# Tokens of expert pairs by indirect transfer, and v's blocks first in the gated MLP, in a four-layer diffusion backbone

## The chip, the core and the metric

The kernel runs on one core of a Trainium2 chip: TensorE (PE; its weight loads are PEld), VectorE (DVE), ScalarE (ACT), GpSimd (POOL) and SyncE (SP), fed by 16 DMA engines. The metric is device time of one execution in microseconds, the median of the runs. The profile is of one execution; a line L1004 is line 1004 of the kernel before.

## What is computed

One inference step of a trunk of four layers, all in float32, over 256 tokens (128 context, 128 latent) of width 1024. Each layer has its own token mixer and then a mixture of experts (MoE); each sub-layer is RMSNorm, a modulation by the conditioning, the sub-layer, and a gated residual add. Two pieces matter here. The third mixer is a gated MLP:

```python
uv = jax.nn.gelu(h @ w_in)                       # 256 x 4096
u, v = uv[..., :GMLP_DFF], uv[..., GMLP_DFF:]
v = rmsnorm(v, g_v)                              # over all 2048 columns of v
v = einsum('gpq,bnqgc->bnpgc', w_s, v) + b_s     # 8 groups, 128 x 128 each
return (u * v) @ w_out
```

The MoE routes each token to 2 of 16 experts, each a gated MLP of width 512:

```python
act = silu(t @ w_gate) * (t @ w_up)              # of the chosen experts
out = sum over chosen experts of weight * (act @ w_down)
```

## The kernel before, in words

All engine programs are written out by hand and tied by semaphores. SP alone loads weights, in blocks of 2048 KB, into seven rooms: four of the `ring`, two in the `arena`, and one made of `gate` and `acc` that is loaded as two halves (L433). The list `ISSUE` fixes the order of the loads; a load waits until the block that used its room before has been multiplied (`slot_done`, in `room_free`). PE's `arrive(k)` waits for a block.

**MoE.** Every expert's weights are read, two experts (a pair) at a time, x = 0 to 7. An expert has 64 slots for tokens, so a pair works on 128 rows. Per pair six blocks arrive: G.0, G.1 (gate), U.0, U.1 (up), D.0, D.1 (down). After the routing, ACT writes the normed tokens as rows into `xn` (two tiles of 128 rows, `tok_ev`). VectorE makes `onehot` (which token stands in which slot) and `onehot_w` (the same with the routing weight) for a pair (`build_onehot`). PE's order for a pair is: `gate_product(x)` and `up_product(x)` (L1004), `down_product(x-1)` (L1039), `act_transposes(x)` (L1024), `gather(x+1)` (L986: tokens times `onehot`, 16 products of 128 columns, which turn and choose the rows in one step; then two transposes of `onehot_w` at L991), and `scatter(x-1)` (L1055: back to the tokens, by `ghT`). ACT evicts the gathered tokens to `xg` and the turned map to `ghT` (L1347, L1349), and `scatter` waits for the evictions of `xg`. VectorE multiplies gate and up (L1737) and adds the results to the residual stream `hid` (L1746, L1750). A matmul on float32 stands in the trace as two records, a transpose as one.

**Third mixer** (layer 2 of 0 to 3). Eight blocks I0 to I7 of `w_in`: I0 to I3 make u in channel-major form (`dense_chan`, L582), I4 to I7 make v in token-major form (`dense_tok`, L589). ACT applies gelu from four PSUM banks in turn. Then ACT squares and sums v (L1237) and takes the root (L1242), VectorE scales v (L1611), PE mixes each of eight groups by a 128 x 128 matrix (L830), VectorE adds the bias and multiplies by u (L1618, L1622, semaphore `sp_ev`), and PE maps back with blocks O0 to O3 (L589 in `out_proj`). O0 and O2 use the first half of the channels, groups 0 to 3, and O1 and O3 the second.

Of the kernel before, what the change touches and what calls it, by code (L numbers as in the profile page):

```python
# [23 lines left out]
P = 128  # L24
# [34 lines left out]
EARLY = 3  # L59

# [7 lines left out]
def mixed(n, mains, lead=()):  # L68
# [11 lines left out]
    mixed(2, [f"I{j}" for j in range(8)]) + [f"O{j}" for j in range(4)] + ada_names(3, (0,)),  # L80
# [76 lines left out]
def build(nc, a, o):  # L157

    ctx = ExitStack()
    with ctx:  # L160
# [34 lines left out]
        spilt = sb("spilt", [P, E + 1])  # L195
        ovi = ctx.enter_context(nc.sbuf_tensor("ovi", [P, 1], mybir.dt.int32))
# [14 lines left out]
        onehot = carve(2048, S, P)  # L211
        onehot_w = carve(2304, S, P)
# [109 lines left out]
        onehot_ready, gt_mm, gt_ev = sem("onehot_ready"), sem("gt_mm"), sem("gt_ev")  # L322
        xg_mm, xg_ev = sem("xg_mm"), sem("xg_ev")
# [134 lines left out]
        def _(pool):  # L458
# [97 lines left out]
            for e in range(2):  # L556
                pool.wait_ge(st_out[e], 32 * SG // 2)
            pool.wait_ge(seg_ready, 2 * S * SG)
            gate_spread(DEPTH - 1, 1)
# [14 lines left out]
        def _(pe):  # L574
# [29 lines left out]
            def out_proj(n, src, halves):  # L604

                for j in range(2):
                    for kk in range(halves):
                        k = AT[n, f"O{j * halves + kk}"]
                        arrive(k)
                        for s in range(S):  # L610
# [77 lines left out]
            for n, l in enumerate(LAYERS):  # L688
# [118 lines left out]
                elif l == 2:  # L807
                    for j in range(8):
                        k = AT[n, f"I{j}"]
                        arrive(k)  # L810
                        for x in range(2):
                            u = 2 * j + x
# [8 lines left out]
                        ada_after(n, j)  # L821
                    pe.wait_ge(small_in[2], 32)
                    pe.wait_ge(vn_ready, S)
                    for g in range(SG):
                        if g >= 4:
                            pe.wait_ge(sp_ev, g - 3)
                        for ci in range(2):
# [5 lines left out]
                    pe.wait_ge(sp_ev, SG)  # L833
# [143 lines left out]
                def gather(x):  # L977

                    G = PAIRS * n + x
                    pe.wait_ge(onehot_ready, G + 1)  # L980
                    for t in range(2):
                        pe.wait_ge(xg_ev, 2 * G)
                        for cc in range(4):
                            c = 4 * t + cc
                            for s in range(S):
                                last = nc.tensor.matmul(bank(4 + t, 4, P)[:, cc, :], xn[:, s, c * P:(c + 1) * P], onehot[:, s, :],  # L986
                                                        start=(s == 0), stop=(s == 1))
                        last.then_inc(xg_mm, 1)
                    pe.wait_ge(gt_ev, G)
                    for s in range(S):  # L990
                        last = nc.tensor.transpose(bank(3, S, P)[:, s, :], onehot_w[:, s, :], mat("ident"))  # L991
# [129 lines left out]
        def _(act):  # L1121
# [57 lines left out]
            for n, l in enumerate(LAYERS):  # L1179
# [693 lines left out]
```

## Time and profile before

| | us |
|---|---|
| median of three runs | 1901.43 (1901.33 to 1902.21) |
| the profiled execution | 1897.69 |
| its span, first to last instruction | 1895.9 |
| PE busy | 1768.6 (93%) |
| VectorE busy | 526.8 (28%) |
| ScalarE busy | 361.9 (19%) |
| share of 16 DMA engines' time: SP's queue, GpSimd's queue | 76.1%, 4.5% |

The page gives busy time by engine, then the span in 40 slices of 47.4 us with a digit per slice for each engine's busy share, for TensorE's granted clock and for the DMA engines, and the GB/s that they moved. A chain of waits is followed back from the last instruction; most of it is PE. A busy TensorE is not one at its peak, and a busy share over the whole span hides that the stages have different limits.

### The profile page before, as it was taken

Reading aid. Unit: us, or ns where it says so; the run is one execution under the profiler, and the core shown is the slowest. Engines: PE = TensorE matmul, PEld = TensorE weight load, DVE = VectorE, ACT = ScalarE, POOL = GpSimd, SP = SyncE. Lnnn points to the kernel's source line nnn. Section 1 sums busy time; section 2 is a strip of 40 time slices with the busy share of each in tenths; the row PEclk is TensorE's granted clock in tenths of the full one; section 3 lists DMA queues with packets and bytes.
Section 4 is the critical chain, followed back from the end, with each engine's and each line's share of the span. In section 5 each row is a group of like instructions: output and inputs, shape, how many; then the busy total and the mean of one; then the engine's idle time right before and its main releaser. Section 6 shows DMA issues by size and latency. Waiting matters only on the chain.

```text
span 1895.9 us, 20913 instructions
## 1 busy us (share of the span) xinstructions
PE 1768.6 (93%) x8794; PEld 939.6 (50%) x8794; DVE 526.8 (28%) x1149; ACT 361.9 (19%) x669; POOL 101.8 (5%) x171
## 2 busy tenths in 40 slices
PE   5999999899999999999889999999999979899995
PEld 2454344376554343366345444337785654544341
DVE  1131121310530221310032122224346871312123
ACT  2031111110421011121102111013224631211111
POOL 1000000000000000000000000000005730000000
PEclk9989999999899999999989999999999979799998
DMA  9999999997379999897436999989844735399991
GB/s 385 368 380 429 427 429 428 393 352 275 101 311 382 429 428 429 335 360 292 172 134 264 382 428 429 429 335 335 327 141 150 217 122 222 149 429 427 429 428 78
DMA packets 92850, 614.10 MB, mean 324 GB/s; under 512 B 7504, under 2 KB 7728, under 8 KB 51408
## 3 DMA queue, kind: packets, MB, share of 16 engines
q1 hardware_dynamic: 85584, 585.36, 76.1%
q0 software_dynamic: 7168, 27.33, 4.5%
q8 instruction: 74, 1.21, 0.3%
q14 instruction: 24, 0.20, 0.0%
HBM read 608.34 MB, written 4.33 MB: 323 GB/s over the span
## 4 chain that ended last, share of the span: by engine, by line
PE 86%; DVE 5%; DMA 3%; ACT 3%; issue 2%; POOL 0%; SPq 0%; DVEq 0%; ACTq 0%; POOLq 0%
PE psum L1004 23%; PE psum L589 15%; PE psum L582 12%; PE psum L1039 12%; PE psum L986 6%; PE psum L1055 6%; PE psum L632 4%; DMA ring<-in_ada_w 3%; PE psum L955 1%; PE psum L911 1%; PE psum L1024 1%; ACT arena L1347 1%; DVE arena L1682 1%; PE psum L673 1%; PE psum L655 1%
## 5 line engine op out<-in xcount | busy, mean ns | idle before, releaser
L1004 PE MATMUL psum<-ring,arena 128*64 128x512 f32 x1152 | 342.9, 594 | 0.0
L582 PE MATMUL psum<-at,ring 128*128 128x256 f32 x1024 | 224.4, 380 | 0.0
L582 PEld LDWEIGHTS psum<-at,ring 128*128 128x128 f32 x1024 | 193.5, 190 | 30.3 <-issue 2.9
L1004 PE MATMUL psum<-arena 128*64 128x512 f32 x608 | 190.0, 594 | 0.0
L1004 PEld LDWEIGHTS psum<-ring,arena 128*64 128x64 f32 x1152 | 107.9, 137 | 165.2 <-issue 165.2
L1746 DVE TENSOR_TENSOR outtmp<-psum,gate 128x512 f32<-128x512 f32 x128 | 87.7, 686 | 345.0 <-PE psum L1055 345.0
L1039 PE MATMUL psum<-ring,arena 128*64 128x512 f32 x624 | 183.1, 593 | 0.0
L589 PE MATMUL psum<-ring,at 128*128 128x512 f32 (+1 forms) x416 | 171.5, 569 | 0.4 <-DVE at L1600 0.4
L1055 PE MATMUL psum<-arena 128*128 128x512 f32 x256 | 117.6, 602 | 25.0 <-ACT arena L1347 14.3
L589 PE MATMUL psum<-ring,arena 128*128 128x512 f32 x288 | 127.3, 604 | 6.4 <-DVE arena L1622 5.7
L1737 DVE TENSOR_TENSOR arena<-arena,psum 128x512 f32<-128x512 f32 x32 | 34.0, 1064 | 356.7 <-PE psum L1004 356.7
L986 PE MATMUL psum<-arena,xn 128*128 128x128 f32 x1024 | 123.4, 280 | 3.7 <-issue 3.7
L986 PEld LDWEIGHTS psum<-arena,xn 128*128 128x128 f32 x1024 | 120.0, 196 | 7.2 <-issue 7.2
L589 PEld LDWEIGHTS psum<-ring,at 128*128 128x128 f32 x416 | 75.5, 190 | 85.7 <-issue 84.2
L1354 ACT ACTIVATE arena<-psum 128x1024 f32<-128x1024 f32 x32 | 32.7, 1023 | 411.6 <-PE psum L1039 411.6
L1039 PEld LDWEIGHTS psum<-ring,arena 128*64 128x64 f32 x624 | 58.1, 137 | 92.1 <-issue 92.1
L1004 PEld LDWEIGHTS psum<-arena 128*64 128x64 f32 x608 | 59.1, 137 | 87.0 <-issue 87.0
L632 PE MATMUL psum<-ring,condT 128*32 128x512 f32 x688 | 89.5, 654 | 11.0 <-DMA ring<-in_ada_w 10.4
L589 PEld LDWEIGHTS psum<-ring,arena 128*128 128x128 f32 x288 | 55.7, 194 | 76.5 <-issue 69.7
L1039 PE MATMUL psum<-arena 128*64 128x512 f32 x272 | 91.5, 592 | 0.0
L1750 DVE TENSOR_TENSOR hid<-hid,outtmp 128x512 f32<-128x512 f32 x128 | 88.6, 692 | 4.4
L1055 PEld LDWEIGHTS psum<-arena 128*128 128x128 f32 x256 | 46.0, 189 | 80.3 <-issue 66.7
(248 smaller groups left out, 1610.9 us busy)
## 6 DMA issues: line engine op xcount, KB each, us to landing
ring<-in_ada_w SPq DMA_DIRECT2D x43, 2048.0 KB, 10.0
ring<-in_moe_w_down SPq DMA_DIRECT2D x39, 2048.0 KB, 17.2
ring<-in_moe_w_up SPq DMA_DIRECT2D x38, 2048.0 KB, 13.9
ring<-in_moe_w_gate SPq DMA_DIRECT2D x34, 2048.0 KB, 15.7
arena<-in_moe_w_gate SPq DMA_DIRECT2D x22, 2048.0 KB, 12.3
arena<-in_moe_w_down SPq DMA_DIRECT2D x17, 2048.0 KB, 15.8
arena<-in_moe_w_up SPq DMA_DIRECT2D x16, 2048.0 KB, 14.5
ring<-in_ssd_w_in SPq DMA_DIRECT2D x12, 2048.0 KB, 9.9
```

The lines of the kernel that those rows point to most:

```text
L582: last = nc.tensor.matmul(dst, slot(k)[:, c, m * P:(m + 1) * P], src[:, c, :], start=(c == 0), stop=(c == nk - 1))
L589: last = nc.tensor.matmul(dst, src[:, c0 + c, s * P:(s + 1) * P], slot(k)[:, wc0 + c, 0:cols], start=(start and c == 0), stop=(stop and c ...
L632: last = nc.tensor.matmul(ps[7][32 * g:32 * g + 32, :], condp[:, 2 * q + c, :], slot_rows(k)[:, c, g * SLOT_COLS:(g + 1) * SLOT_COLS], sta ...
L655: last = nc.tensor.matmul(turned[:, g0:g1, m, :], adarow[r0:r1, m * P:(m + 1) * P], chosen, start=True, stop=True)
L986: last = nc.tensor.matmul(bank(4 + t, 4, P)[:, cc, :], xn[:, s, c * P:(c + 1) * P], onehot[:, s, :], start=(s == 0), stop=(s == 1))
L1004: last = nc.tensor.matmul(ps[b][e * CAP:(e + 1) * CAP, :], rows, slot_half(k + e, 4, h)[:, c, :], start=(h == 0 and c == 0), stop=(h == 1 ...
L1039: last = nc.tensor.matmul(ps[6 + j][e * CAP:(e + 1) * CAP, :], actT[:, 2 * h + c, e * CAP:(e + 1) * CAP], slot_half(k + e, 2, h)[:, c, j * ...
L1055: nc.tensor.matmul(ps[row_bank(x, i)][:, :], ghT[:, x % 3, s * P:(s + 1) * P], ysb[:, x % 2, j * SLOT_COLS:(j + 1) * SLOT_COLS], start=Tru ...
L1354: A(ysb[:, x % 2, :].rearrange("p (j n) -> p j n", j=2), psum[:, 6:8, :], ACT.Copy).then_inc(y_ev, 1)
L1737: V.tensor_tensor(actv[:, 0, :].rearrange("p (c q) -> p q c", c=FF // P), turned(sgl[:, 0, :]), turned(ps[1]), ALU.mult)\
L1746: V.tensor_tensor(outtmp[:, j, :], ps[row_bank(x, i)][:, :], gate[:, 1, s, cols], ALU.mult).then_inc(out_scaled, 1)
L1750: last = V.tensor_tensor(hid[:, s, cols], hid[:, s, cols], outtmp[:, j, :], ALU.add)
```

## The change

It has two parts. In the **MoE**, only pair 0 still gathers with `onehot` products (`gather_first`). For pairs 1 to 7 the token rows come by an indirect transfer: GpSimd stores the normed tokens to memory once per layer (`xrows`, 256 rows of 4 KB), and for each pair reads 128 of these rows back into one of the two tiles of `xn`, by row numbers in `idx`. PE makes the row numbers (`prepare`: two products of `onehot` with the token numbers `tokid`, one column, behind the two transposes of `onehot_w`), VectorE copies them out as integers (`prepared`), and PE turns the rows that arrived with eight transposes (`turned_rows`). `onehot` and `onehot_w` get two buffers, `prepare(x+2)` stands behind `scatter(x-1)`, and the eviction of `ghT` moves from ACT to VectorE. The weight loads and their order in the MoE stay. In the **third mixer** the blocks run in the order I4 to I7, I0 to I3; ACT's squares and roots follow the eighth half block; a group's product waits for the bank that gelu must have left; and the map back waits for four groups ahead of O0 and for eight ahead of O1, and no longer for all eight ahead of O0.

```diff
+V_FIRST = (4, 5, 6, 7, 0, 1, 2, 3)
...
-    mixed(2, [f"I{j}" for j in range(8)]) + [f"O{j}" for j in range(4)] + ada_names(3, (0,)),
+    mixed(2, [f"I{j}" for j in V_FIRST]) + [f"O{j}" for j in range(4)] + ada_names(3, (0,)),
...
+        tokid = sb("tokid", [P, S])
+        idx = ctx.enter_context(nc.sbuf_tensor("idx", [P, PAIRS], mybir.dt.int32))
+        xrows = [nc.dram_tensor(f"xrows{i}", (T, D), FP32, kind="Internal").ap() for i in range(DEPTH)]
...
-        onehot = carve(2048, S, P)
-        onehot_w = carve(2304, S, P)
+        onehot = [carve(2048, S, P), carve(6912, S, P)]
+        onehot_w = [carve(2304, S, P), carve(7168, S, P)]
...
-            for e in range(2):
-                pool.wait_ge(st_out[e], 32 * SG // 2)
-            pool.wait_ge(seg_ready, 2 * S * SG)
-            gate_spread(DEPTH - 1, 1)
+                if l == 3:
+                    for e in range(2):
+                        pool.wait_ge(st_out[e], 32 * SG // 2)
+                    pool.wait_ge(seg_ready, 2 * S * SG)
+                    gate_spread(n, 1)
+                pool.wait_ge(tok_ev, 4 * (n + 1))
+                pool.dma_start(xrows[n].rearrange("(s p) c -> p s c", p=P), xn[:, :, :]).then_inc(xn_saved, 16)
+                pool.wait_ge(xn_saved, 16 * (n + 1))
+                for x in range(1, PAIRS):
+                    pool.wait_ge(idx_ready, LAST * n + x)
+                    pool.wait_ge(xg_mm, 2 * (PAIRS * n + max(1, x - 1)))
+                    pool.indirect_dma_start(xn[:, x % 2, :], None, xrows[n], bass.IndirectOffsetOnAxis(idx[:, x:x + 1], 0))\
+                        .then_inc(rows_in, 16)
...
+                        if n == 2:
+                            pe.wait_ge(sp_ev, SG // 2 * (kk + 1))
...
                 elif l == 2:
-                    for j in range(8):
+                    for i, j in enumerate(V_FIRST):
                         k = AT[n, f"I{j}"]
                         arrive(k)
                         for x in range(2):
-                            u = 2 * j + x
+                            u = 2 * i + x
...
-                        ada_after(n, j)
+                        ada_after(n, i)
...
                     for g in range(SG):
                         if g >= 4:
                             pe.wait_ge(sp_ev, g - 3)
+                        else:
+                            pe.wait_ge(m_ev, 13 + g)
...
-                    pe.wait_ge(sp_ev, SG)
                     out_proj(n, uT, 2)
...
+                def turned_rows(x):
+
+                    G = PAIRS * n + x
+                    pe.wait_ge(rows_in, 16 * (LAST * n + x))
+                    pe.wait_ge(xg_ev, 2 * G)
+                    for t in range(2):
+                        for cc in range(4):
+                            c = 4 * t + cc
+                            last = nc.tensor.transpose(bank(4 + t, 4, P)[:, cc, :], xn[:, x % 2, c * P:(c + 1) * P], mat("ident"))
+                        last.then_inc(xg_mm, 1)
+
+                def prepare(x):
+
+                    G = PAIRS * n + x
+                    pe.wait_ge(onehot_ready, G + 1)
                     pe.wait_ge(gt_ev, G)
                     for s in range(S):
-                        last = nc.tensor.transpose(bank(3, S, P)[:, s, :], onehot_w[:, s, :], mat("ident"))
+                        last = nc.tensor.transpose(bank(3, S, P)[:, s, :], onehot_w[x % 2][:, s, :], mat("ident"))
+                    if x:
+                        for s in range(S):
+                            last = nc.tensor.matmul(ps[3][:, T:T + 1], onehot[x % 2][:, s, :], tokid[:, s:s + 1], start=(s == 0), stop=(s == 1))
                     last.then_inc(gt_mm, 1)
...
                 pe.wait_ge(tok_ev, 4 * (n + 1))
-                gather(0)
+                gather_first()
+                prepare(0)
                 if n < 3:
                     pe.wait_ge(mod_ready, 3 * (n + 1) + 1)
                 for x in range(PAIRS):
                     gate_product(x)
+                    if x == 0:
+                        prepare(1)
                     up_product(x)
                     if x:
                         down_product(x - 1)
                     else:
-                        gather(1)
+                        turned_rows(1)
                     act_transposes(x)
                     if 0 < x < LAST:
-                        gather(x + 1)
+                        turned_rows(x + 1)
                     if x:
                         scatter(x - 1)
+                    if x + 2 < PAIRS:
+                        prepare(x + 2)
...
-                        j, x = divmod(u, 2)
+                        i, x = divmod(u, 2)
+                        j = V_FIRST[i]
...
                         if x:
-                            late_evicted(n, j)
...
+                            late_evicted(n, i)
+                        if u == 7:
+                            act.wait_ge(m_ev, 8)
+                            for s in range(S):
+                                A(acc[:, :, :].rearrange("p a b -> p (a b)"), vg[:, s, :], ACT.Square,
+                                  accum_out=stat[:, 6 + s:7 + s]).then_inc(vsq, 1)
+                                act.wait_ge(vsq, s + 1)
+                            for s in range(S):
+                                act.wait_ge(vvar, s + 1)
+                                A(stat[:, 10 + s:11 + s], stat[:, 8 + s:9 + s], ACT.Sqrt).then_inc(vrstd, 1)
...
-                    act.wait_ge(gt_mm, G + 1)
-                    A(ghT[:, x % 3, :], ps[3][:, 0:T], ACT.Copy).then_inc(gt_ev, 1)
...
-                if G:
-                    dve.wait_ge(xg_mm, 2 * G)
-                    dve.wait_ge(gt_mm, G)
+                if x == 2:
+                    dve.wait_ge(xg_mm, 2 * (PAIRS * n + 1))
+                if G > 1:
+                    dve.wait_ge(gt_mm, G - 1)
...
+            def prepared(n, x):
+
+                dve.wait_ge(gt_mm, PAIRS * n + x + 1)
+                if x:
+                    V.tensor_copy(idx[:, x:x + 1], ps[3][:, T:T + 1]).then_inc(idx_ready, 1)
+                V.tensor_copy(ghT[:, x % 3, :], ps[3][:, 0:T]).then_inc(gt_ev, 1)
...
                 dve.wait_ge(gate_in, 16 * (2 * n + 2))
                 build_onehot(n, 1)
+                prepared(n, 0)
                 for x in range(PAIRS):
+                    if x == 0:
+                        prepared(n, 1)
+                    if x + 2 < PAIRS:
+                        build_onehot(n, x + 2)
                     activated(x)
                     if x:
                         for i in range(4):
                             add_rows(x - 1, i)
                     if x + 2 < PAIRS:
-                        build_onehot(n, x + 2)
+                        prepared(n, x + 2)
```

PE's order in the MoE of layer 0, from the down products of pair 0 on; `arena` holds activations, `xn` the token rows. Before:

```order
L1039 MATMUL psum<-ring,arena 64x512 x16
L1024 MATMUL psum<-mats,arena 128x128 x4
L986 MATMUL psum<-arena,xn 128x128 x16
L991 MATMUL psum<-mats,arena 128x128 x2
L1055 MATMUL psum<-arena 128x512 x4
```

and now:

```order
L1075 MATMUL psum<-ring,arena 64x512 x16
L1060 MATMUL psum<-mats,arena 128x128 x4
L1015 MATMUL psum<-mats,xn 128x128 x8
L1091 MATMUL psum<-arena 128x512 x4
L1024 MATMUL psum<-mats,arena 128x128 x2
L1027 MATMUL psum<-tokid,arena 128x1 x2
```

Sixteen products became eight transposes of `xn`, and the map's two transposes (L991, now L1024) moved behind the scatter together with two index products (L1027).

PE's order in the third mixer, from its third block on; `at` is the normed input, L632 (now L648) and L655 (L671) belong to the next modulation. Before:

```order
L582 MATMUL psum<-at,ring 128x256 x32
L632 MATMUL psum<-ring,condT 32x512 x16
L640 MATMUL psum<-biasT,mats 32x128 x16
L582 MATMUL psum<-at,ring 128x256 x32
L655 MATMUL psum<-mats,adarow 128x2x2 x4
L589 MATMUL psum<-ring,at 128x512 x64
L830 MATMUL psum<-arena 128x128 x32
L589 MATMUL psum<-ring,arena 128x512 x64
```

and now:

```order
L603 MATMUL psum<-ring,at 128x512 x16
L648 MATMUL psum<-ring,condT 32x512 x16
L656 MATMUL psum<-biasT,mats 32x128 x16
L603 MATMUL psum<-ring,at 128x512 x16
L671 MATMUL psum<-mats,adarow 128x2x2 x4
L596 MATMUL psum<-at,ring 128x256 x128
L848 MATMUL psum<-arena 128x128 x32
L603 MATMUL psum<-ring,arena 128x512 x64
```

The rows with `ring,at` (v) stood last and are now first; the group products (L830, now L848) follow u's blocks (L582, now L596), and the map back behind them is the same.

GpSimd's order from the second gate spread of layer 0 into layer 1. Before:

```order
L467 DMA gate<-gate_rows 128x2048
L465 DMA gate_rows<-gaterow 2x512 x2
L467 DMA gate<-gate_rows 128x2048
L485 DMA arena<-in_rpb_band 128x2048
L486 DMA arena<-in_cache_kT 128x1024
L487 DMA arena<-in_cache_v 128x16x64
L465 DMA gate_rows<-gaterow 2x512 x2
L467 DMA gate<-gate_rows 128x2048
```

and now:

```order
L472 DMA gate<-gate_rows 128x2048
L470 DMA gate_rows<-gaterow 2x512 x2
L472 DMA gate<-gate_rows 128x2048
L567 DMA xrows<-xn 128x2x1024
L572 DMA xn<-xrows,idx 128x1024 x7
L490 DMA arena<-in_rpb_band 128x2048
L491 DMA arena<-in_cache_kT 128x1024
L492 DMA arena<-in_cache_v 128x16x64
```

A store of the rows and seven indirect transfers stand between layer 0's gate rows and layer 1's small loads; the same two rows stand in each layer.

## Rows read from the trace of the kernel before

**Rows 1.** The page: the span, and two of its rows of 40 slices
```profile
span 1895.9 us, 20913 instructions
...
PE   5999999899999999999889999999999979899995
...
DMA  9999999997379999897436999989844735399991
GB/s 385 368 380 429 427 429 428 393 352 275 101 311 382 429 428 429 335 360 292 172 134 264 382 428 429 429 335 335 327 141 150 217 122 222 149 429 427 429 428 78
```
**Rows 2.** The chain of waits in layer 1's MoE: start us, us, what
```profile
618.82 13.88 PE psum L1004 x64
632.70 6.87 PE psum L1039 x32
640.16 3.59 PE psum L986 x32
644.62 3.67 PE psum L1055 x8
648.29 13.88 PE psum L1004 x64
```
**Rows 3.** Windows: stretch, length, busy (x) of PE, PEld, DVE, ACT, POOL, PEclk, DMA share, GB/s
```profile
586.00:773.00 187.00, 183.06 (x916) 80.33 (x916) 42.81 (x67) 23.43 (x40) 0.00 (x0) 1.00 1.00 424
577.30:581.20 3.90, 3.90 (x22) 1.29 (x18) 0.00 (x0) 0.60 (x1) 0.00 (x0) 1.00 0.52 130
808.40:811.70 3.30, 3.30 (x19) 1.60 (x21) 1.68 (x5) 1.92 (x5) 1.11 (x2) 0.50 1.08 403
```
**Rows 4.** SP's issue and landing of D6's last block (layers 0, 1, 3); D6's start, from the chain
```profile
L433 SPq DMA_DIRECT2D acc<-in_moe_w_down x1: 435/435/435, 324.9 to 324.9; - x1
DMA to landing us min/median/max: 16.6/17.7/18.8
347.13 6.89 PE psum L1039 x32
...
L393 SPq DMA_DIRECT2D ring<-in_moe_w_down x1: 328/328/328, 757.5 to 757.5; - x1
DMA to landing us min/median/max: 15.6/15.6/15.6
780.09 6.89 PE psum L1039 x32
...
L393 SPq DMA_DIRECT2D ring<-in_moe_w_down x1: 328/328/328, 1829.8 to 1829.8; - x1
DMA to landing us min/median/max: 16.8/16.8/16.8
1852.48 6.89 PE psum L1039 x32
```
**Rows 5.** Timeline of the third mixer: start us, us, engine, line, op, tiles, shape, [idle before]
```profile
935.80 3.60 PE L589 MATMUL psum<-ring,at 128*128 128x512 f32 x8
948.27 7.23 PE L830 MATMUL psum<-arena 128*128 128x128 f32 x48 [8.88 <-DVE arena L1611]
950.43 0.48 DVE L1618 SCALAR_TENSOR_TENSOR arena<-psum,vecs,arena 128x256 f32<-128x256 f32 x1 [2.31 <-PE psum L830]
957.41 1.16 PE L830 MATMUL psum<-arena 128*128 128x128 f32 x8 [0.55 <-DVE arena L1622]
964.25 5.93 PE L589 MATMUL psum<-ring,arena 128*128 128x512 f32 x8 [5.67 <-DVE arena L1622]
```
**Rows 6.** Timeline of PE in layer 0's MoE: transposes of four and of two tiles
```profile
206.57 0.66 PE L1024 MATMUL psum<-mats,arena 128*128 128x128 f32 x4
210.64 0.38 PE L991 MATMUL psum<-mats,arena 128*128 128x128 f32 x2
```
**Rows 7.** The page's DMA queues: GpSimd's, with packets, MB, share of 16 engines
```profile
q0 software_dynamic: 7168, 27.33, 4.5%
```
**Rows 8.** Timeline of PE behind layer 1's MoE: a gap, then norm transposes
```profile
808.06 1.75 PE L673 MATMUL psum<-mats,xn 128*128 128x128 f32 x8 [1.97 <-DVE xn L1427]
```
**Rows 9.** GpSimd's transfer of 512 KB at 1823 in layer 3's MoE: KB, us to landing
```profile
arena<-in_final_g POOLq DMA_DIRECT2D x1, 512.0 KB, 11.7
```

More of the change, by code:

```diff
@@ L322, in build @@
         onehot_ready, gt_mm, gt_ev = sem("onehot_ready"), sem("gt_mm"), sem("gt_ev")
+        xn_saved, idx_ready, rows_in = sem("xn_saved"), sem("idx_ready"), sem("gathered_rows_in")
         xg_mm, xg_ev = sem("xg_mm"), sem("xg_ev")
@@ L975, in _, with gather_first @@
                     ada_turned(n + 1, 0)
-                def gather(x):
-                    G = PAIRS * n + x
+                def gather_first():
+                    G = PAIRS * n
                     pe.wait_ge(onehot_ready, G + 1)
@@ L985, in gather @@
                             for s in range(S):
-                                last = nc.tensor.matmul(bank(4 + t, 4, P)[:, cc, :], xn[:, s, c * P:(c + 1) * P], onehot[:, s, :],
+                                last = nc.tensor.matmul(bank(4 + t, 4, P)[:, cc, :], xn[:, s, c * P:(c + 1) * P], onehot[0][:, s, :],
                                                         start=(s == 0), stop=(s == 1))
                         last.then_inc(xg_mm, 1)
+                def turned_rows(x):
[10 more added lines that the diff above has]
+                    pe.wait_ge(onehot_ready, G + 1)
                     pe.wait_ge(gt_ev, G)
                     for s in range(S):
-                        last = nc.tensor.transpose(bank(3, S, P)[:, s, :], onehot_w[:, s, :], mat("ident"))
+                        last = nc.tensor.transpose(bank(3, S, P)[:, s, :], onehot_w[x % 2][:, s, :], mat("ident"))
+                    if x:
+                        for s in range(S):
+                            last = nc.tensor.matmul(ps[3][:, T:T + 1], onehot[x % 2][:, s, :], tokid[:, s:s + 1], start=(s == 0), stop=(s == 1))
                     last.then_inc(gt_mm, 1)
@@ L1227, in _ @@
                         else:
-                            act.wait_ge(m_mm, j + 1)
+                            act.wait_ge(m_mm, i + 1)
                         if j < 4:
-                            A(uT[:, 2 * u:2 * u + 2, :], bank(u % 4, 2, T), ACT.Gelu_apprx_tanh).then_inc(m_ev, 1)
+                            A(uT[:, 4 * j + 2 * x:4 * j + 2 * x + 2, :], bank(u % 4, 2, T), ACT.Gelu_apprx_tanh).then_inc(m_ev, 1)
                         else:
@@ L1233, in _ @@
                         if x:
-                            late_evicted(n, j)
-                    act.wait_ge(m_ev, 16)
-                    for s in range(S):
-                        A(acc[:, :, :].rearrange("p a b -> p (a b)"), vg[:, s, :], ACT.Square,
-                          accum_out=stat[:, 6 + s:7 + s]).then_inc(vsq, 1)
-                        act.wait_ge(vsq, s + 1)
-                    for s in range(S):
-                        act.wait_ge(vvar, s + 1)
-                        A(stat[:, 10 + s:11 + s], stat[:, 8 + s:9 + s], ACT.Sqrt).then_inc(vrstd, 1)
+                            late_evicted(n, i)
[8 more added lines that the diff above has]
+                                A(stat[:, 10 + s:11 + s], stat[:, 8 + s:9 + s], ACT.Sqrt).then_inc(vrstd, 1)
                 else:
@@ L1408, in _ @@
             dve.wait_ge(pool_chain, EG)
+            link(V.tensor_reduce(tokid[:, 0:1], mat("t_gt"), AX.X, ALU.add))
+            link(V.tensor_scalar(tokid[:, 1:2], tokid[:, 0:1], float(P), None, ALU.add))
             def root_input(col_in, col_out, width, signal):
@@ L1546, in build_onehot @@
                 slots = mats[:, MAT_AT["iota"], 1:CAP + 1].unsqueeze(1).unsqueeze(1).to_broadcast(shape)
-                link(V.tensor_tensor(heads(onehot[:, :, :]), slots, of_pair(place), ALU.is_equal))
-                V.tensor_tensor(heads(onehot_w[:, :, :]), heads(onehot[:, :, :]), of_pair(w16), ALU.mult).then_inc(onehot_ready, 1)
+                link(V.tensor_tensor(heads(onehot[x % 2]), slots, of_pair(place), ALU.is_equal))
+                V.tensor_tensor(heads(onehot_w[x % 2]), heads(onehot[x % 2]), of_pair(w16), ALU.mult).then_inc(onehot_ready, 1)
+            def prepared(n, x):
[3 more added lines that the diff above has]
+                V.tensor_copy(ghT[:, x % 3, :], ps[3][:, 0:T]).then_inc(gt_ev, 1)
             for n, l in enumerate(LAYERS):
```

## The prediction

> **What bounds the kernel now.** I read the slices first. In the four MoE stretches TensorE is busy in nearly every tenth, and the DMA digits stand at 9 with 427 to 429 GB/s in many of the same slices [rows 1]. So two things are full at once there, and a reader must find out which one has room. The chain of waits shows the pace of one pair of experts: 64 matmul records for gate and up (13.88 us), 32 for down (6.87), 32 for the gather (3.59), 8 for the scatter (3.67), and the next pair starts 648.29 - 618.82 = 29.47 us later [rows 2]. No weight wait stands in that chain, so TensorE sets the pace. But the weights of a pair are six blocks of 2048 KB, 12.58 MB, and in the steady stretch of layer 1 the engines move 424 GB/s at a busy share of 1.00 [rows 3]: 12.58 MB / 0.424 = 29.7 us. TensorE and the transfers run at the same pace, and neither has more than a little room.
>
> How much room is seen where the tightest block lands. The last block that the product D6 needs is issued at 324.9 in layer 0 and lands 18.8 us later, at 343.7; D6 starts at 347.13, so the block is 3.4 us early. In layer 1 it lands at 757.5 + 15.6 = 773.1 against 780.09 (7.0 us early), in layer 3 at 1829.8 + 16.8 = 1846.6 against 1852.48 (5.9 us early) [rows 4]. Of the layers 1 to 3 these are the first and the last; I take their middle, 6.5 us, for layer 2. A TensorE that becomes faster in the MoE runs into the weights after 3 to 7 us per layer. That is the fact on which this forecast rests.
>
> The other place is the third mixer. Its last block's matmuls begin at 935.80 and take 3.60 us, to 939.40; the group products wait 8.88 us for the scaled v and start at 948.27; VectorE starts on them at 950.43, and the map back starts at 964.25, after VectorE's eighth group [rows 5]. From 939.40 to 964.25 the chain holds 24.9 us in which TensorE does little.
>
> **Third mixer.** With v's blocks first, the squares, the root and the scaling of v follow the eighth of sixteen half blocks and lie beside about 55 us of matmuls; ScalarE has four PSUM banks of slack there, and a half block of 16 records takes twice 3.60 us. The group products can start right after the last half block, near 939.5. One group's matmuls take 1.16 us, so VectorE starts near 940.7. Its pace is (964.25 - 950.43) / 8 = 1.73 us per group [rows 5]. The map back now waits for four groups, 940.7 + 4 x 1.73 = 947.6, and stands behind the eighth group's matmuls, which wait for the same fourth group: 948.7. That is 964.25 - 948.7 = 15.5 us earlier. Groups 5 to 8 end near 954.6, beneath the first 14 us of the map back, so the second wait costs nothing. Before, the first eight records of the map back took 5.93 us against 3.60 for eight of the same shape at full clock [rows 5]: 2.3 us lost to half clock. In the new order TensorE is idle about half of the last 4 us ahead of that point; I take half of the loss as saved, 1.1 us, with 0 and 2.3 as ends. All later loads hang on TensorE's releases and move along. **Sum: -16.6 us** (-15.5 to -17.8).
>
> **MoE, TensorE's side.** Per pair the 16 gather products (3.59 us) [rows 2] become eight transposes. Four transposes of this size take 0.66 us [rows 6], so eight take 1.3 at most. The map's two transposes (0.38 us for two) [rows 6] stay, but move behind the scatter, and two index products of one column join them; I count these as two more transposes, 0.4 us, with 0.1 and 0.8 as ends. TensorE's own pace falls by about 3.59 - 1.3 - 0.4 = 1.9 us a pair, over seven pairs more than 11 us a layer. This gain cannot be had, because of the next part.
>
> **MoE, transfers.** Added per layer are a store of the 256 token rows (1.05 MB) and seven indirect transfers of 128 rows of 4 KB (0.524 MB each). The trace has no indirect transfer. Since the engines stand at share 1.00, its least price is its bytes at the rate of that stretch, 0.524 / 0.424 = 1.24 us [rows 3]; nothing below is open while the engines are full. The upper end is the rate of the software queue over the whole run: 27.33 MB in 4.5% of 1895.9 us (85.3 us) [rows 1, 7], that is 320 GB/s and 1.64 us. I take 1.24, since that queue also carried the 4 KB and 64 KB pieces that lower its mean. Seven make 8.7 us a layer; all seven are issued before D6's last block lands (pair 7's at the end of pair 5).
>
> The store costs 1.05 / 0.424 = 2.5 us. In layer 1 the engines run at 130 GB/s from 577.3 to 581.2 [rows 3], room for (424 - 130) x 3.9 = 1.15 MB between the store and the first late block, so it is hidden; I assume the same for layers 2 and 3, where TensorE's router phase leaves the ring full in the same way. In layer 0 the weights follow one another without such a hole once its store is issued, and I charge 2.5 us (0 as the other end).
>
> D6 then starts when its block lands. Layer 0: 8.7 + 2.5 - 3.4 = +7.8. Layer 1: 8.7 - 7.0 = +1.7. Layer 2: 8.7 - 6.5 = +2.2. Layer 3: 8.7 - 5.9 = +2.8. **Sum: +14.5 us.** D7 needs two more blocks, 2 x 2.10 / 0.424 = 9.9 us, and follows D6 by D6's 6.87 us, the scatter's 3.67 [rows 2] and two short waits, so it adds nothing.
>
> The Trainium skill, in DMA: Bandwidth & Descriptors, section Bandwidth, gives 6.15 us of engine time for 1 MB issued from GpSimd, 341 GB/s; by that an estimate for 0.524 MB is 1.54 us, and the total would be 8 us later than the one below, which is the slower rival's side. No row here shows that size alone in a full stretch at such a rate; the mean of the queue lies even lower.
>
> **Two smaller terms.** First, TensorE now stops in front of D products, 29.7 + 1.2 against 29.5 - 1.9, some 3 us a pair. A gap of 1.97 us at 808.06 was followed by 3.3 us at half clock [rows 3, 8], a loss of 1.65 us. Inside the loop such a loss is made up, because TensorE waits anyway; only the one behind D6's wait stays. I count it in two layers of four: +3.3 us (0 to 6.6). Second, the first indirect transfer of a layer is asked for after G0, with only U0 (half of 13.88 us) to hide it. The one 512 KB software transfer in a full stretch took 11.7 us to land [rows 9], so TensorE waits up to 5 us in pair 0. Most of that is taken back from the gather; what is left can free a ring slot late. I take +1 us in all (0 to 6). The same page of the Trainium skill, section Anatomy of one DMA, fits 2.0 us plus bytes at 436 GB/s, 3.2 us for this size; by it this term would be nothing. The row here says 11.7 under load.
>
> The new VectorE work (two small copies a pair) and GpSimd's waits have no one behind them: VectorE idles through gate and up, and GpSimd has nothing else to issue in a MoE but the last norm's weights.
>
> **How the numbers follow.** -16.6 + 14.5 + 3.3 + 1.0 = +2.2 us. The profiled execution took 1897.7 us (span 1895.9) [rows 1], the median of the runs is 1901.4; the terms are small against both, so I add them to the median: **1903.6**. Faster or slower counts from 0.2%, 3.8 us, about what a measurement of this kernel can tell from no change.
>
> **The rivals.**
> - *Forecast*: the transfers give back in the MoE what the mixer gains. 0.45, 1903.6.
> - *A little faster*: the same, but the clock stays up behind every wait, layer 0 hides its store, and the map back starts at full clock: -17.8 + 14.5 - 2.5 = -5.8, 1895.6. Nothing excludes it; three things must go well. 0.14.
> - *The rows travel free*: the weights keep landing as before, and each layer gains its room too: -15.5 - 3.4 - 7.0 - 6.5 - 5.9 = -38, 1863. Share 1.00 speaks against it. 0.06.
> - *Slower, by the price of an indirect transfer*: the engines spend 1.64 us on each, the mean price of their queue, instead of 1.24. 28 x 0.4 = 11.2, and 0.8 for layer 0's store: 1915. It decides from (3.8 - 2.2) / 28 above 1.24 on, that is from 1.30 us. For it: the mean of all software transfers. Against: rows of 4 KB are not small. 0.27.
> - *Slower, by late rows*: twice the 11.7 us. Pair 0 then waits 23.4 - 6.9 = 16.5 us in each layer, of which I take 6 as hidden, the room of the tightest block: 4 x 10.5 = +42, 1945. Against: 11.7 us was measured with the engines full. 0.08.
>
> That gives faster 0.20, same 0.45, slower 0.35. The range 1895 to 1917 leaves out the free rows and the late rows, 0.14.
>
> **What would show it.** In the changed profile the map back should start about 9 to 10 us behind the last half block and the groups' wait be gone. In the MoE, DMA must stay at 9 with some 424 GB/s, gate, up and down keep their durations, D products wait for the ring (a new row under weight waits, 2 to 3 us each from pair 3 on), and a pair take near 30.9 us, though TensorE works less. If pairs run at 28 us, the bound was not the transfers and this forecast is wrong. If first pairs show long waits in front of the transposes, the late rows are the cause.

## The result

The changed kernel takes 1914.3 us (median of five runs, 1911.9 to 1915.3), the kernel before 1901.3: a ratio of 1.0075 (95% interval 1.0058 to 1.0092), so it is slower by about 13 us. The forecast's likeliest time was 1903.6, no change. The time lies inside its range, near the upper end, and where the rival with the dear transfers had put it. The runs below show that it got there for another reason.

The page of the changed kernel, its answers to [rows 1] and [rows 7], the shares of the chain, and three groups of its costliest instructions (busy us, mean ns, idle time before them and who ended it):

```profile
span 1912.5 us, 19900 instructions
...
PE   5998888999998999899999899889999979799894
...
DMA  9999999997279999998357899998844725599992
GB/s 380 367 397 427 426 425 426 415 348 294 91 286 379 427 426 424 419 371 333 132 220 311 364 425 427 427 391 317 304 159 138 232 95 232 211 406 424 428 426 108
...
q0 software_dynamic: 12288, 46.20, 7.0%
...
PE 64%; DMA 26%; DVE 5%; ACT 2%; issue 2%; POOL 0%; SPq 0%; POOLq 0%; DVEq 0%; ACTq 0%
...
L1075 PE MATMUL psum<-ring,arena 128*64 128x512 f32 x624 | 194.0, 624 | 21.1 <-DMA ring<-in_moe_w_down 17.3
...
L1091 PE MATMUL psum<-arena 128*128 128x512 f32 x256 | 117.6, 602 | 40.7 <-ACT arena L1390 31.5
...
L572 POOL DMA_INDIRECT xn<-xrows,idx x28 | 27.3, 974 | 703.8 <-DVE idx L1598 688.1
```

TensorE is now below 9 in several slices of the MoE, while the DMA digit stays at 9 and the rate at 424 to 427 GB/s. A quarter of the chain is DMA, and the down products (L1075) wait 17.3 us for weights: the MoE has gone over from TensorE to the transfers. The scatter (L1091) also waits 31.5 us for the eviction of the next pair's tokens, 1.3 us at each of 24 scatters (14.3 us before): the gather's products and the map's transposes no longer fill that time. Where the weights set the end, this costs nothing.

The two profiled spans differ by 1912.5 - 1895.9 = 16.6 us (the run before that was profiled is one of its faster ones). G, U and D stand for the gate, up and down products, with the pair's number behind them: D6 is the down product of pair 6. Cut at the ends of pair 0's gate product (G0) and of the last down product (D7) of each layer, in us, after minus before:

| stretch | forecast | traces |
|---|---|---|
| start to the last down product of layer 0 | +7.8 | +8.9 |
| from there to pair 0's gate product, layer 1 | 0 | +2.3 |
| MoE of layer 1 from there | +1.7 | +5.5 |
| to pair 0's gate product, layer 2 (third mixer) | -16.6 | -16.5 |
| MoE of layer 2 | +2.2 | +5.7 |
| to pair 0's gate product, layer 3 | 0 | +1.5 |
| MoE of layer 3 | +2.8 | +8.3 |
| rest | 0 | +0.8 |
| clock behind D6, late rows | +3.3, +1.0 | in the rows of the MoE |
| sum | +2.2 | +16.5 |

The mixer's part came out as forecast. The miss is in the MoE of layers 1 to 3: 19.5 us, where the forecast had 6.7 and a good part of the 4.3 us of its two small terms.

The third mixer after (timeline, PE's and VectorE's rows, start us and us), to be held against [rows 5]:

```profile
934.65 21.53 PE L596 MATMUL psum<-at,ring 128*128 128x256 f32 x99
956.02 5.90 PE L848 MATMUL psum<-arena 128*128 128x128 f32 x48
...
957.20 0.48 DVE L1669 SCALAR_TENSOR_TENSOR arena<-psum,vecs,arena 128x256 f32<-128x256 f32 x1 [48.71 <-PE psum L848]
...
964.18 1.16 PE L848 MATMUL psum<-arena 128*128 128x128 f32 x8 [0.55 <-DVE arena L1673]
965.17 20.34 PE L603 MATMUL psum<-ring,arena 128*128 128x512 f32 x47
```

The last block ends at 956.2 and the map back starts at 965.17, 9.0 us later; before it was 24.9. The wait of 8.88 us ahead of the groups is gone. The 47 records of the map back run at 0.43 us each, at full clock from the first (granted clock 1.00 from 965.2 to 985; before, 0.61 over its first eight records).

Pair 0 of layer 1 after (chain of waits; the answers to [rows 2] and [rows 4] in this layer are its last lines):

```profile
591.58 11.76 DMA xn<-xrows,idx
603.34 0.04 issue
603.38 1.97 PE psum L1015 x8
...
607.27 14.00 PE psum L1040 x64
...
774.39 22.10 DMA ring<-in_moe_w_down
796.49 0.14 issue
796.63 7.10 PE psum L1075 x32
```

The rows of pair 1 are asked for at 591.58: pair 0's gate product has ended at 589.4, the row numbers stand at 590.3, and the store that they are read from lands at 591.3. They take 11.8 us. PE's timeline has a gap of 6.25 us before L1015 at 603.38, and the transposes behind it take 1.97 us. At the other end D6 starts 0.14 us behind its block.

### The profile page after: what moved, and what is told of

It is laid out like the page before. It is cut to its first block, busy times and chain, and to the rows that moved or that the text cites. A ratio compares the mean times of both kernels' runs of the same rounds, so it can differ in the third digit from the quotient of the medians.

```text
span 1912.5 us, 19900 instructions
## 1 busy us (share of the span) xinstructions
PE 1728.4 (90%) x8234; PEld 896.2 (47%) x8234; DVE 540.7 (28%) x1211; ACT 351.3 (18%) x639; POOL 132.4 (7%) x203
## 3 DMA queue, kind: packets, MB, share of 16 engines
q0 software_dynamic: 12288, 46.20, 7.0%
## 4 chain that ended last, share of the span: by engine, by line
PE 64%; DMA 26%; DVE 5%; ACT 2%; issue 2%; POOL 0%; SPq 0%; POOLq 0%; DVEq 0%; ACTq 0%
DMA ring<-in_moe_w_down 15%; PE psum L603 15%; PE psum L1075 12%; PE psum L596 12%; PE psum L1040 9%; PE psum L648 4%; DMA acc<-in_moe_w_down 3%; DMA ring<-in_ada_w 3%; DMA xn<-xrows,idx 2%; DMA arena<-in_moe_w_down 2%; PE psum L1091 2%; PE psum L928 1%; PE psum L972 1%; PE psum L1003 1%; ACT arena L1395 1%
## 5 line engine op out<-in xcount | busy, mean ns | idle before, releaser
L1040 PE MATMUL psum<-ring,arena 128*64 128x512 f32 x1152 | 345.2, 596 | 0.0
L596 PE MATMUL psum<-at,ring 128*128 128x256 f32 x1024 | 223.6, 380 | 0.0
L1075 PE MATMUL psum<-ring,arena 128*64 128x512 f32 x624 | 194.0, 624 | 21.1 <-DMA ring<-in_moe_w_down 17.3
L596 PEld LDWEIGHTS psum<-at,ring 128*128 128x128 f32 x1024 | 193.7, 190 | 28.4 <-issue 1.6
L1040 PEld LDWEIGHTS psum<-ring,arena 128*64 128x64 f32 x1152 | 108.1, 138 | 157.1 <-issue 156.9
L1091 PE MATMUL psum<-arena 128*128 128x512 f32 x256 | 117.6, 602 | 40.7 <-ACT arena L1390 31.5
L1075 PEld LDWEIGHTS psum<-ring,arena 128*64 128x64 f32 x624 | 63.3, 143 | 116.3 <-issue 116.2
L648 PE MATMUL psum<-ring,condT 128*32 128x512 f32 x688 | 90.1, 659 | 10.0 <-DMA ring<-in_ada_w 9.3
L1075 PE MATMUL psum<-arena 128*64 128x512 f32 x272 | 93.3, 607 | 3.8 <-DMA arena<-in_moe_w_down 2.7
L1091 PEld LDWEIGHTS psum<-arena 128*128 128x128 f32 x256 | 46.0, 189 | 96.0 <-issue 82.4
L1413 ACT ACTIVATE arena<-psum 128x512 f32<-128x512 f32 x32 | 19.1, 597 | 327.8 <-PE psum L1040 327.8
L572 POOL DMA_INDIRECT xn<-xrows,idx x28 | 27.3, 974 | 703.8 <-DVE idx L1598 688.1
## 6 DMA issues: line engine op xcount, KB each, us to landing
arena<-in_moe_w_gate SPq DMA_DIRECT2D x22, 2048.0 KB, 19.2
```

Of the source, the lines that this page charges most:

```text
L572: pool.indirect_dma_start(xn[:, x % 2, :], None, xrows[n], bass.IndirectOffsetOnAxis(idx[:, x:x + 1], 0))\
L596: last = nc.tensor.matmul(dst, slot(k)[:, c, m * P:(m + 1) * P], src[:, c, :], start=(c == 0), stop=(c == nk - 1))
L648: last = nc.tensor.matmul(ps[7][32 * g:32 * g + 32, :], condp[:, 2 * q + c, :], slot_rows(k)[:, c, g * SLOT_COLS:(g + 1) * SLOT_COLS], sta ...
L1040: last = nc.tensor.matmul(ps[b][e * CAP:(e + 1) * CAP, :], rows, slot_half(k + e, 4, h)[:, c, :], start=(h == 0 and c == 0), stop=(h == 1 ...
L1075: last = nc.tensor.matmul(ps[6 + j][e * CAP:(e + 1) * CAP, :], actT[:, 2 * h + c, e * CAP:(e + 1) * CAP], slot_half(k + e, 2, h)[:, c, j * ...
L1091: nc.tensor.matmul(ps[row_bank(x, i)][:, :], ghT[:, x % 3, s * P:(s + 1) * P], ysb[:, x % 2, j * SLOT_COLS:(j + 1) * SLOT_COLS], start=Tru ...
```

## The experiments

Times are medians; ratios are against the kernel before on the same chip, with their 95% intervals.

**Each part alone.** First, the edits of the diff from `V_FIRST` to the third mixer's ScalarE program, on the kernel before:

```diff
+V_FIRST = (4, 5, 6, 7, 0, 1, 2, 3)
...
-    mixed(2, [f"I{j}" for j in range(8)]) + ...
+    mixed(2, [f"I{j}" for j in V_FIRST]) + ...
```

> The kernel before with the third mixer's part of the change alone (v's blocks first, map back behind half of the groups); the MoE is that of before. The forecast's term is -16.6 us (-15.5 to -17.8): 1901.3 - 16.6 = 1884.7. The traces of before and after put the end of the third mixer 18.2 us closer, which would make 1883. A rival: the MoE of layer 2 gives some of it back, since its loads start at another moment; then less than 14 us would be left.

Measured: 1881.7 us, 0.9908 (0.9891 to 0.9926), -17.8 us. Then the changed kernel without these edits:

```diff
-V_FIRST = (4, 5, 6, 7, 0, 1, 2, 3)
```

> The changed kernel with the third mixer as before, so the indirect transfers alone. The forecast's terms are +14.5 +3.3 +1.0 = +18.8 us: 1920. If the two parts add up, it is the measured +13 plus what the mixer gains, 16.6 to 18.2: +30 to +31, 1932. A rival in which the parts disturb one another (the third mixer's gain is larger or smaller beside the transfers) gives a sum that misses by over 4 us.

Measured: 1929.8 us, 1.0170 (1.0149 to 1.0192), +30.3 us. The parts add up within 2 us (-17.8 + 30.3 = +12.5 against the ratio's +14). So one part is a clear gain, and the loss is that of the indirect transfers: +30, not the +18.8 of the forecast's terms.

**No stop in pair 0.** The changed kernel with pair 1 by products:

```diff
+FIRST_BY_ROWS = {0: 2, 1: 2, 2: 2, 3: 2}
...
-                for x in range(1, PAIRS):
+                for x in range(by_rows, PAIRS):
...
+                    if x < FIRST_BY_ROWS[n]:
+                        products(x)
+                        return
```

> The changed kernel, but pair 1 is gathered by products too, so rows come by transfer for pairs 2 to 7. Theory of the late rows: TensorE no longer stops 5 to 6 us in pair 0, G1's blocks come free on time, the engines lose nothing behind it; that gives back 2 to 3.5 us in each of layers 1 to 3, and one transfer less 1.24 us in each layer: -11 to -15 against after, 1899 to 1903. Theory of the price (an indirect transfer takes 1.64 us of the engines, pair 0's stop costs nothing): only one transfer a layer is saved, 4 x 1.64 = -6.6, 1908.

Measured: 1898.2 us, 1.0004 (0.9989 to 1.0019), about 14 us below the changed kernel. That is what the theory of the late rows gave, and twice what the price theory allows. What the stop costs is seen in the windows behind pair 0, in layer 1. After (stretch, length, busy of PE, PEld, DVE, ACT, POOL, PEclk, DMA share, GB/s):

```profile
603.40:614.40 11.00, 11.00 (x52) 6.33 (x54) 1.31 (x4) 1.79 (x3) 0.97 (x1) 0.81 0.92 390
614.40:617.40 3.00, 3.00 (x18) 0.98 (x14) 0.00 (x0) 0.60 (x1) 0.00 (x0) 1.00 0.71 187
640.00:790.00 150.00, 138.25 (x626) 53.77 (x624) 35.58 (x59) 16.04 (x26) 3.75 (x4) 0.99 1.01 426
```

and the same places with pair 1 by products:

```profile
596.60:608.00 11.40, 11.40 (x75) 6.78 (x75) 2.01 (x5) 1.68 (x3) 1.26 (x1) 1.00 1.00 426
608.00:611.00 3.00, 3.00 (x16) 1.01 (x14) 0.00 (x0) 0.60 (x1) 0.00 (x0) 1.00 1.01 430
```

and before:

```profile
586.00:596.50 10.50, 10.50 (x66) 5.71 (x66) 1.05 (x3) 1.96 (x4) 0.00 (x0) 1.00 1.01 431
596.50:599.50 3.00, 3.00 (x16) 1.01 (x14) 0.00 (x0) 0.60 (x1) 0.00 (x0) 1.00 0.98 421
```

G1 ends 25.0 us behind G0 in the changed kernel, 19.2 with pair 1 by products and 18.3 before. Not all of these 6.7 us are the stop itself: the granted clock is 0.81 over the 11 us behind it, so the same work takes 11 x 0.19 = 2.1 us longer. SP can issue the next block only into G1's room, at 614.45; by then one block is left under way, which lands at 615.6. The engines fall to 187 GB/s for 3 us and stood at 390 in the 11 us ahead. Against 424 that is 3 x 237 / 424 + 11 x 34 / 424 = 1.7 + 0.9 = 2.6 us of transfer time that is lost for good, since the engines then stay full (share 1.01 in the last line of the first view).

**What the transfers take from the engines.** Three kernels separate it. The same transfers into a tile that nothing reads, all pairs by products (each transfer also waits here for the one before it, and D7 for all of them):

```diff
-                    pool.indirect_dma_start(xn[:, x % 2, :], None, ...
+                    pool.indirect_dma_start(at[:, x % 2 * 4:x % 2 * 4 + 4, :]..., None, ...
...
-                            last = nc.tensor.transpose(bank(4 + t, 4, P)[:, cc, :], xn[:, x % 2, ...
+                    gather_first(x)
```

> The changed kernel with the same store and the same 28 indirect transfers, issued at the same points, but into a tile that nothing reads; all pairs are gathered by products as before. What the transfers take from the engines is left, and TensorE never waits for rows. By the forecast's prices (1.24 us each, layer 0's store 2.5): -18.2 + 14.5 = -3.7 against before, 1898. With 1.64 us each: 28 x 0.4 more, +8, 1909. By the theory of late rows this kernel is some 12 to 16 us faster than after; by the theory of the price it is within 5 us of after, 1909 to 1914.

The stores alone, all pairs by products:

```diff
+FIRST_BY_ROWS = {0: 8, 1: 8, 2: 8, 3: 8}
```

> The changed kernel with the four stores of the token rows but no indirect transfer and no row numbers: all pairs are gathered by products, with the map's transposes and its eviction where the changed kernel has them. From the landings of the runs so far the store shifts D6's last block by some 0.7 us in layers 1 to 3 and 4.2 in layer 0 (the forecast: 0 and 2.5). Rooms of 3.4 to 6.9 us cover that but for 0.8 us in layer 0: within 2 us of the run with the mixer's part alone, 1882 to 1884. If the new order of the small steps in itself delays TensorE (it was 4 us a layer slower in the run with unused transfers, index products included), it comes out 8 to 16 us above, 1890 to 1898.

Neither store nor transfer, with the transposes of the changed kernel, which turn rows that nobody chose:

```diff
-                pool.dma_start(xrows[n]...).then_inc(xn_saved, 16)
...
-                    pool.indirect_dma_start(xn[:, x % 2, :], None, xrows[n], ...)
...
-                    pe.wait_ge(rows_in, 16 * (LAST * n + x))
```

> The changed kernel without the store and without the indirect transfers: TensorE turns the token rows that lie in xn, unchosen, for pairs 1 to 7, so the choice of the tokens of these pairs is left out. All of TensorE's saving stays, no byte is added. If the weights' landing was the next bound, as the forecast has it, D6 starts when its block lands: 3.1 us earlier in layer 0 and some 6.6, 6.3 and 5.5 us in layers 1 to 3, -21.5 in all, and with the third mixer's -17.8 about 1860. If TensorE set the pace of the MoE alone, seven pairs of 1.9 us a layer come out: -53 and -17.8, 1829.

Measured: 1905.6 (1.0035, 1.0022 to 1.0047), 1888.6 (0.9937, 0.9912 to 0.9961) and 1864.1 us (0.9819, 0.9797 to 0.9842). The first missed both expectations: it is 9 us faster than the changed kernel, between the two theories. The total is not the thing to read there, because TensorE's own end is late: with products in the new order of the small steps, D7 ends 4.0 us later than before in each of layers 1 to 3, and D6's block is there in time. The landing of that block is the measure. It is read from two rows, for layer 1: the start and length of pair 0's gate product, and the issue and landing of D6's last block. Unused transfers:

```profile
582.51 7.09 PE L1036 MATMUL psum<-arena 128*64 128x512 f32 x32
...
L398 SPq DMA_DIRECT2D ring<-in_moe_w_down x1: 328/328/328, 772.9 to 772.9; - x1
DMA to landing us min/median/max: 21.2/21.2/21.2
```

Stores alone:

```profile
577.26 7.09 PE L1048 MATMUL psum<-arena 128*64 128x512 f32 x32
...
L401 SPq DMA_DIRECT2D ring<-in_moe_w_down x1: 328/328/328, 765.3 to 765.3; - x1
DMA to landing us min/median/max: 15.1/15.1/15.1
```

The block lands (772.9 + 21.2) - (582.5 + 7.1) = 204.5 us behind the gate product in the one, 196.0 in the other. Read in this way for all (layers 1 / 2 / 3), with the end of D7 beside it:

| kernel | D6's last block lands | D7 ends |
|---|---|---|
| before | 195.0 / 195.2 / 196.1 | 221.2 / 221.2 / 221.3 |
| stores alone | 196.0 / 196.4 / 197.7 | 222.8 / 222.8 / 222.8 |
| unused transfers | 204.5 / 204.4 / 205.7 | 225.2 / 225.2 / 225.3 |
| pair 1 by products | 203.2 / 203.2 / 204.7 | 222.9 / 222.9 / 224.4 |
| changed kernel | 207.1 / 207.3 / 208.2 | 226.8 / 226.9 / 229.6 |
| neither store nor transfer | 195.5 / 195.4 / 196.5 | 215.2 / 216.8 / 216.2 |

The shift of some 12.1 us in the changed kernel falls into three pieces (means over the three layers): 1.3 that the kernel with the stores alone already shows (stores alone minus before), seven transfers 8.1, 1.16 us each (unused transfers minus stores alone), and 2.7 for pair 0's stop (changed kernel minus unused transfers). The last agrees with the 2.6 of the windows. In the second piece TensorE can't be the cause, though it is the later side in both kernels and the block is issued 2.4 us later with the unused transfers: the engines are full all the while (share 1.01 from 600 to 794 there, 1.00 from 595 to 780 with the stores alone).

The first piece is not shown to be the store. It is largest in layer 3 (1.6 us), where the store lands at 1632.6, 11 us ahead of the end of G0 and with no weight block under way. From there to the landing the engines are as full as before, but move 422 GB/s instead of 424. The kernel with neither store nor transfer is 0.4 us late too; it shares the new order of the small steps.

The last row of the table shows what the forecast rests on. With all of TensorE's saving and no byte added, the block lands where it did, within 0.5 us, and D6 starts right behind it (chain, layer 1):

```profile
751.25 22.10 DMA ring<-in_moe_w_down
773.35 0.14 issue
773.48 7.10 PE psum L1067 x32
```

A faster TensorE wins 4.4 to 6.0 us in each of these layers, not the 13 of its seven pairs: 1864, against the expected 1860 and the rival's 1829.

**Half of the bytes.**

```diff
-        xrows = [nc.dram_tensor(f"xrows{i}", (T, D), FP32, ...
+        xrows = [nc.dram_tensor(f"xrows{i}", (T, D // 2), FP32, ...
...
-                    pool.indirect_dma_start(xn[:, x % 2, :], None, ...
+                    pool.indirect_dma_start(xn[:, x % 2, 0:D // 2], None, ...
```

> The changed kernel, but only the first 512 of a row's 1024 columns are stored and fetched (128 rows of 2 KB in each of the 28 transfers); the other columns of the tokens of pairs 1 to 7 are left unchosen. TensorE's work is the same. If a transfer is paid by its bytes, each takes 0.62 us instead of 1.24 and the store half: about -4.8 us in each of layers 1 to 3 and -6.5 in layer 0, 1893. If it is paid by the piece (its 128 rows, whatever their length), only the store's half is saved: -2 to -3, 1911.

Measured: 1891.2 us, 0.9952 (0.9932 to 0.9973). The block lands 3.9, 6.0 and 4.9 us earlier than in the changed kernel in layers 1 to 3. The transfers are paid by their bytes.

**Fewer pairs by rows.** With room for only a few transfers, only a few pairs should use them. First pairs 6 and 7 of layers 1 to 3:

```diff
+FIRST_BY_ROWS = {0: 8, 1: 6, 2: 6, 3: 6}
```

> The third mixer's part, and rows by transfer only for pairs 6 and 7 of layers 1 to 3; all others by products. By the account so far TensorE saves 2 x 1.9 us in each of these layers, its D6 then starts some 3.3 to 3.8 us earlier, and the two transfers and the store delay the weights by 2 x 1.24 + 0.7 = 3.2 us, which the 6 to 7 us of room just hold: -10 to -11 against the run with the mixer's part alone, 1871. The rival: the new order of the small steps or a wait of TensorE for the first rows eats the gain, 1880 or later.

Measured: 1880.0 us, 0.9904 (0.9882 to 0.9927): no more than the mixer's part alone. The rival was right. Layer 0, which has no transfer, ends its MoE 1.6 us later than before, by the new order of the small steps; in layers 1 to 3 D7 ends 2.2, 1.0 and 2.1 us earlier than before, and in the last two of them D6 waits for its block. So next one pair, with the small steps of the others left where they were, and the mixer's part once more beside it:

```diff
+FIRST_BY_ROWS = {0: 8, 1: 7, 2: 7, 3: 7}
...
                     if x < FIRST_BY_ROWS[n]:
                         products(x)
+                        prepare(x)
                         return
...
-                    if x + 2 < PAIRS:
+                    if FIRST_BY_ROWS[n] <= x + 2 < PAIRS:
                         prepare(x + 2)
```

> The third mixer's part, the MoE of layer 0 as before, and in layers 1 to 3 rows by transfer for pair 7 alone; the map's transposes of all other pairs stay behind their products, where the kernel before has them. TensorE saves some 2 us in each of the three layers, one transfer and the store delay the weights by 1.2 + 0.9 to 1.6 us, under the room of 6 to 7 us, and the 1.6 us a layer that the new order of the small steps cost in the run with the last two pairs are not paid: 3 x -2 = -6 against the run with the mixer's part alone. If a stop for the rows or a loss of clock takes it back, the two are equal within 2 us.

> The third mixer's part alone once more, beside the run with one pair by rows: 0.9908 of before again (0.989 to 0.993), 1880 to 1884.

Measured: 1876.2 us, 0.9881 (0.9864 to 0.9899), against 1883.3, 0.9904 (0.9887 to 0.9922). The medians are 7 us apart where 6 were expected, but the intervals still overlap, so the gain over the mixer's part alone is not clear of the noise. In the trace D7 ends 1.7 us earlier than before in each of the three layers, and D6's block is 2.0 to 3.4 us early: TensorE does not wait for it.

## Why the prediction was right or wrong

That the time lies inside the range is partly luck. The change of the MoE alone was put at +18.8 us and cost +30, and the range reached that far for the sake of a dear transfer, which the runs do not show.

- **Third mixer: right.** The map back starts 9.0 us behind the last block (forecast 9.2). The clock term was too careful: the map back starts at full clock, so the 2.3 us come whole. The mixer's own end moved by 18.2 us, of which 1.7 are gone again by the next gate product, most of them in the router's 32 products: they take 5.85 us instead of 4.50, at a granted clock of 0.61 instead of 0.81. That -16.5 stands so close to -16.6 is the luck of these two; the mixer's part alone gave -17.8.
- **What bounds the MoE: right.** The steady stretch of layer 1 moves 426 GB/s at share 1.01, D products wait for the ring, and the run without transfers shows that the weights' landing does not depend on TensorE's speed. The forecast had set "pairs run at 28 us" as a sign against itself, and the first pairs behind the stop do run at 27.8 us (the gate products of pairs 2 to 4 start at 634.99, 662.76 and 690.54). There TensorE makes up the stop; from D3 on it waits for the ring, and the next three pairs take 30.1 us in the mean.
- **Price of an indirect transfer: right**, 1.16 us for 1.24, by bytes. The rival with 1.64 us had the right time for a wrong reason. The Trainium skill (DMA: Bandwidth & Descriptors, section Bandwidth), by which the estimate was 1.54 us, is further off than the row; the measurement decides.
- **Layer 0: right.** D6's block lands 12.0 us later (forecast 8.7 + 2.5 = 11.2), and D7 ends 8.9 us later. This layer's landings differ by some 3 us between runs that have nothing in front of them (342.9 to 346.3), so its store's 2.5 can't be checked closer; stores alone gave 3.2.
- **Store hidden in layers 1 to 3: a shift was missed**, 1.3 us each instead of 0, 3.8 in all. That it is the store's is not shown; in layer 3 its bytes can't be it.
- **Late rows: this step failed.** The mechanism was named and the stop in pair 0 was foreseen ("up to 5 us"; 5.1 to 6.3 measured, the first rows of a layer landing after 11.0 to 12.0 us). But "most of that is taken back from the gather" was reckoned on TensorE's side. TensorE is not the bound there: what counts is when G1's room comes free, 6.7 us later than before, and the ring had no more than a little queued. Nor was the clock's loss "inside the loop" made up here: 2.1 of the 6.7 us are it. The term is 2.7 us in each of three layers, 8.0 in all, instead of 1.0 with 6 as its upper end. The rival with rows twice as late had the mechanism, but not the size.
- **Clock behind D6: too large.** Only layer 3 shows it: there D6 ends 8.9 us behind its block, 1.7 more than in layer 1, at a granted clock of 0.81 (1.00 in layer 1). The forecast had 3.3.
- **The start behind a landing** was left out: 0.14 us, and D6 itself takes 7.10 us there instead of 6.89 [rows 4]; 0.35 a layer, 1.4 in all.
- **Small steps at nothing: right only under cover.** Moving the map's transposes behind the scatter costs TensorE 1.6 us a layer, with the index products 4.0. The changed kernel hides this behind the transfers; the run with the last two pairs paid it.

From the forecast to the traces: 2.2, + 7.0 for the late rows (8.0 instead of 1.0), + 3.8 for the shift that the stores alone show in layers 1 to 3, + 1.4 for the starts, + 0.8 for the rest of layer 0, - 1.6 for the clock, - 1.7 for the price (3 x (8.1 - 8.7)), which is 11.9; with the 4.6 us of the stretches between and behind the MoE (2.3 + 1.5 + 0.8) it makes 16.5. Of these 4.6 the traces place most. The 2.3 arise in layer 1's own mixer, where TensorE's small products run at the lower clock for longer: the granted clock is 0.50 from 484 to 500 and 0.86 to 504 before, 0.50 from 493 to 510 and 0.52 to 515.5 after. It does not take transfers in the MoE for that: the run with the mixer's part alone shows 3.2 us in this stretch. Why the stretch differs from run to run stays open, as do the 1.5. The 0.8 are GpSimd's: its closing drain takes 6.2 us instead of 5.1, and 6.0 to 6.2 in every run with 24 or 28 indirect transfers.

## What to carry to other kernels

Where TensorE and the weight stream run at the same pace, price an added transfer by its bytes at the stream's rate, and a saved TensorE instruction only up to the room of the tightest block (here 1.16 us a transfer, and rooms of 3 to 7 us). Then ask of every new wait not whether its engine can catch up, but which buffer it frees late and whether the queue that needs it runs dry; here the 2.6 us of a dry queue were not made up in the full stretch behind it. Use a trade of work for bytes only as far as the room goes: here one pair of eight, worth some 5 us by the traces.

## What was not expected of the hardware

- A store of 1 MB from SBUF took 13.5 to 16.1 us to land in layers 0 to 2, beside weight blocks under way, and 4.4 us in layer 3, where none was. In layer 1 the first rows waited for it until 591.4.
- The indirect transfers of 0.5 MB landed after 7.9 to 12.6 us, 11.3 in the median. The Trainium skill (DMA: Bandwidth & Descriptors, section Anatomy of one DMA) gave an estimate of 3.2 us; beside a full weight stream no run here comes near it. Only with no weight block under way does the trace agree: the half store of layer 3, of the same 0.52 MB, landed in 3.2 us.
- Their software queue took 7.0% of the engines' time for 46.20 MB, 4.5% for 27.33 before: 48.6 us for 18.87 MB more, 388 GB/s, by which 0.524 MB would be 1.35 us. The weights were displaced by less, 1.16 us.
